# Sums of squares of attention heads 0 and 1: taken with one token per partition and spread by a diagonal matrix

## The edit

The narrow form of the sum of squares, its root and its spread are used for all four heads (`NARROW` from 2 to 0). With it go 11 idle products ahead of the narrow sum and 5 ahead of the spread, for heads 0 and 1 too. In step 9 the sum of head 1 is taken ahead of the step's fill. In steps 5 and 8 six idle products are made after the exponentials of the next step's first map. TensorE waits for the copy of the spread roots. ScalarE waits for the maximum last, where it waited for it first.

```diff
-        NARROW = 2
+        NARROW = 0
+        SUM_FIRST = 9
+        def osum_of(n):
+            hd, q = steps1[n]
+            return [("osum", hd - 1)] if hd and q == 1 else []
+        def fills_behind(n):
+            return [*osum_of(n), *plan[n][2]] if n == SUM_FIRST else [*plan[n][2], *osum_of(n)]
...
                 me.count(ins.then_inc(S("turns1").sem, 1), S("turns1"))
-                for use in plan[n][2]:
-                    fill(use)
-                if hd and q == 1:
-                    osum1(hd - 1)
+                if hd > NARROW and q == 3:
+                    eng.wait_ge(S("root_ready").sem, 2 * hd - NARROW)
+                for i, use in enumerate(fills_behind(n)):
+                    if n == 8 and i or n == 5 and use[0] == "osum":
+                        eng.wait_ge(S("exp1").sem, 2 * n + 3)
+                        idle_products(6, spare_b)
+                    if use[0] == "osum":
+                        osum1(use[1])
+                    else:
+                        fill(use)
...
-                    eng.wait_ge(S("negmax1").sem, S("negmax1").next(me))
                     if c == 0:
                         eng.wait_ge(S("turns1").sem, max(0, n - 1))
                         dst = rows1(n)
                     else:
                         eng.wait_ge(S("weights1").sem, max(0, n))
                         dst = other1
+                    eng.wait_ge(S("negmax1").sem, S("negmax1").next(me))
...
-                for use in plan[n][2]:
-                    fill(use)
-                if hd and q == 1:
-                    oroot1(hd - 1)
+                for use in fills_behind(n):
+                    if use[0] == "osum":
+                        oroot1(use[1])
+                    else:
+                        fill(use)
```

More of the change, by code:

```diff
@@ L517, in build @@
         for n, (hd, q) in enumerate(steps1):
-            for use in (*plan[n][0], *plan[n][1], *plan[n][2], *([("osum", hd - 1)] if hd and q == 1 else [])):
+            for use in (*plan[n][0], *plan[n][1], *fills_behind(n)):
                 if use[0] != "hy":
```

## What the kernel has to compute

```python
def _diff_attn(q, k, v, lam):
    s = jnp.einsum("bqhcd,bkhcd->bhcqk", q, k, preferred_element_type=jnp.float32) * (ATT_QK_DIM ** -0.5)
    p = jax.nn.softmax(s, axis=-1)
    w = p[:, :, 0] - lam * p[:, :, 1]
    return jnp.einsum("bhqk,bkhd->bqhd", w.astype(v.dtype), v)

def _diff_post(o, g, lam_init):
    o = _rmsnorm(o, g, SUBLN_EPS) * (1.0 - lam_init)
    return o.reshape(o.shape[0], o.shape[1], ATT_HEADS * ATT_V_DIM)

def _rmsnorm(x, g, eps=NORM_EPS):
    xf = x.astype(jnp.float32)
    y = xf * lax.rsqrt(jnp.mean(xf * xf, axis=-1, keepdims=True) + eps)
    return (y * g.astype(jnp.float32)).astype(x.dtype)
```

## The kernel as it stood

| | |
|---|---|
| time, median of 3 runs | 2495.95 us (2493.18 to 2498.01) |
| the profiled execution, its time | 2494.75 us |
| the profiled execution, its span | 2493.0 us |
| TensorE matmul busy | 2444.3 us, 98% |
| VectorE busy | 1703.9 us, 68% |
| ScalarE busy | 991.8 us, 40% |
| GpSimd busy | 164.0 us, 7% |
| chain that ended last | PE 84%, DVE 9%, ACT 3%, issue 2% |

### Its profile

One profiled execution on the slowest core, in us unless ns is written; L12 is line 12 of the kernel. 1 busy time (PEld: TensorE's weight loads), 2 busy tenths in 40 slices (PEclk: granted clock), 3 DMA queues, 4 the chain that ended last, 5 costly groups with the idle time before them and its releaser, 6 DMA issues.

```text
span 2493.0 us, 28302 instructions
## 1 busy us (share of the span) xinstructions
PE 2444.3 (98%) x11119; PEld 1963.5 (79%) x11119; DVE 1703.9 (68%) x2242; ACT 991.8 (40%) x1334; POOL 164.0 (7%) x236
## 2 busy tenths in 40 slices
PE   9999899999999999999999999999999999999998
PEld 7975368788888888888778788888877777888887
DVE  7985688865658855668987795545699886733334
ACT  4344344422432522334855442122348554422221
POOL 0101230100000000000100000000001000000000
PEclk9999999999999999999999999999999999999999
DMA  8521013555552455553211225554532112223222
GB/s 325 198 94 60 17 44 120 183 196 185 190 203 85 154 175 170 181 165 135 78 62 55 93 93 172 178 181 152 177 112 85 47 47 85 102 84 111 90 90 82
DMA packets 67147, 315.16 MB, mean 126 GB/s; under 512 B 7207, under 2 KB 14759, under 8 KB 45000
## 3 DMA queue, kind: packets, MB, share of 16 engines
q1 hardware_dynamic: 41672, 221.08, 25.6%
q0 software_dynamic: 25344, 92.29, 11.5%
HBM read 311.24 MB, written 2.10 MB: 126 GB/s over the span
## 4 chain that ended last, share of the span: by engine, by line
PE 84%; DVE 9%; ACT 3%; issue 2%; DMA 1%; POOL 0%; DVEq 0%; ACTq 0%
PE psum L792 23%; PE psum L793 23%; PE psum L794 23%; PE psum L1318 3%; PE psum L1043 2%; PE psum L1303 1%; PE psum L986 1%; PE psum L1099 1%; DVE w_lo L2099 1%; PE psum L1189 1%; DMA w_raw<-in_w 1%; PE psum L1374 1%; PE psum L1125 1%; DVE cols L2467 1%; DVE squares L1988 0%
## 5 line engine op out<-in xcount | busy, mean ns | idle before, releaser
L2099 DVE TENSOR_TENSOR w_lo<-w_raw,w_hi 128x2048 fp32r<-128x2048 f32 (+1 forms) x190 | 414.2, 2180 | 326.0 <-ACT w_hi L1506 323.5
L792 PE MATMUL psum<-x_hi,w_hi 128*128 128x512 f32 x1568 | 618.2, 394 | 3.5 <-DVE w_lo L2099 2.4
L793 PE MATMUL psum<-x_lo,w_hi 128*128 128x512 f32 x1568 | 610.9, 390 | 0.0
L794 PE MATMUL psum<-x_hi,w_lo 128*128 128x512 f32 x1568 | 610.8, 390 | 0.0
L1506 ACT ACTIVATE w_hi<-w_raw 128x2048 fp32r<-128x2048 f32 (+1 forms) x190 | 346.7, 1825 | 511.6 <-DMA w_raw<-in_w 510.7
L793 PE MATMUL psum<-hidden_lo,w_hi 128*128 128x512 f32 (+1 forms) x971 | 375.4, 387 | 0.0
L792 PEld LDWEIGHTS psum<-x_hi,w_hi 128*128 128x128 f32 x1568 | 294.7, 188 | 72.2 <-issue 4.5
L792 PE MATMUL psum<-hidden_hi,w_hi 128*128 128x512 f32 (+1 forms) x907 | 351.2, 387 | 0.0
L794 PE MATMUL psum<-hidden_hi,w_lo 128*128 128x512 f32 (+1 forms) x907 | 350.5, 386 | 0.0
L793 PEld LDWEIGHTS psum<-x_lo,w_hi 128*128 128x128 f32 x1568 | 294.8, 188 | 63.2 <-issue 3.1
L794 PEld LDWEIGHTS psum<-x_hi,w_lo 128*128 128x128 f32 x1568 | 294.8, 188 | 61.7
(11 more groups left out here) (498 smaller groups left out, 3464.2 us busy)
## 6 DMA issues: line engine op xcount, KB each, us to landing
w_raw<-in_w SPq DMA_DIRECT2D x160, 1024.0 KB, 4.9
ada_w<-in_ada POOLq DMA_DIRECT2D x158, 512.0 KB, 4.0
w_raw<-in_w SPq DMA_DIRECT2D x32, 704.0 KB, 4.1
big<-in_ada POOLq DMA_DIRECT2D x18, 512.0 KB, 7.0
big<-in_ada_first SPq DMA_DIRECT2D x8, 1024.0 KB, 16.3
extra<-in_w_uq SPq DMA_DIRECT2D x8, 384.0 KB, 3.3
residual<-in_xT SPq DMA_DIRECT2D x2, 1024.0 KB, 7.0
cond_row<-in_c_row SPq DMA_DIRECT2D x4, 512.0 KB, 4.7
```

The source lines that it names most:

```text
L792: mm(o, w_h, x_h, start=first, stop=False)
L793: mm(o, w_h, x_l, start=False, stop=False)
L794: return mm(o, w_l, x_h, start=False, stop=last)
L2099: v.tensor_tensor(wl[:, r, 0:n], raw[:, r, 0:n], wh[:, r, 0:n].bitcast(f32), ALU.subtract).then_inc(w_split.sem, 1)
```

## Forecast, written ahead of the run

No single engine bounds the attention steps, but a chain from scores to transpose, with TensorE on most of it. -2.3 (reciprocal) - 2.6 (table load) - 3.9 (clock) + 6.5 (products, spreads) is about -2.3 us: 2493.5 us, range 2486 to 2501.

## Timing with the edit

The edit hardly moved the run time (+0.39%).

The changed kernel takes 2503.72 us, median of 6 runs (2502.61 to 2505.52), against 2494.33 us, median of 6 runs of the kernel before on the same chip (2493.18 to 2498.01). The ratio is 1.0039 with a 95% interval of 1.0029 to 1.005: 9.4 us slower.

What follows compares the result with a forecast made beforehand.

Steps and rivals of the forecast that it cites:

- half of TensorE's new work falls into time in which it waited anyway: Heads 0 and 1: of 13.2 us of idle products and spreads, about half fills TensorE waits; 6.5 us delays the next scores.
- The clock: Around the old sums of heads 0 and 1, granted 0.66 and 0.62: staying at 2.4 GHz gives back 3.9 us.
- The reciprocals: VectorE, heads 0 and 1: two wide reciprocals of 3.35 us go; only head 1's is on the chain, gaining 2.3 us.
- The table load: ScalarE loads the exponentials' table, 1.28 us, while the maximum is still being taken; counted twice on the chain, 2.6 us.
- a case for the other side: Heads 0 and 1: products and spreads precede awaited scores, clock falls, table loads stay; about 2504 us, no chance of its own.

## Review

### Why the prediction was wrong

The forecast was 2493.5 us, 2486 to 2501; 2503.7 us were measured. The main cause of the 9.4 us is the idle products (matmuls of ones that nobody reads) that come with the narrow roots of heads 0 and 1, 11 ahead of each sum and 5 ahead of each spread: with the 22 taken out alone, the kernel took 2497.5 us (ratio 1.0015 to the kernel before, against 1.0039 for the change), and with all 32 out 2495.6 us (1.0006, interval 0.9996 to 1.0016). The 22 are worth 6.0 us by these ratios, clear of the intervals; the other 10 are within them, and stand at 2.1 us in the traces. With the wide roots put back alone, and every other edit kept, the kernel took 2492.2 us (0.9999).

- **The failed step: half of TensorE's new work falls into time in which it waited anyway.** The forecast had 13.2 us of idle products and spreads and let only 6.5 us push the scores back. The size of the work was nearly right (12.0 us more of idle products in the trace, 2.4 us more of spreads), its place was not. TensorE works in order, and the products stand straight in front of scores for which the maximum, the exponential and the weights wait. In the trace of the changed kernel nearly all of the new work is on the chain of waits (the work that ended last, followed back from each piece to what released it): 3.80 us for the 17 products ahead of head 0's sum, 1.53 us for 6 in step 8, 2.69 us for the 11 ahead of head 1's sum, and 1.38 us of products and 0.88 us of spread for each of the two heads, 12.5 us together. The 3.1 us of idle time that was to take some of it up was before the old sum of head 1. With the sum ahead of the fill that wait was gone, and another had come behind the sum, 1.67 us for the table load and the root. With the fill put back ahead of the sum, the wait of 3.08 us was back, but the products stand behind it in the program and not in it; they took 5.03 us there, at a granted clock of 0.50, and the kernel took 2502.0 us. In neither order did the products fill it. To be on the chain is not yet a loss: the 12 products that are not part of the narrow form, 6 in step 5 and 6 in step 8, are on it too, and the kernel with the wide roots, which keeps them, lost nothing by them. There the clock came back in exchange (1.00 from 228 to 244 us, where it was 0.89 before, and 1.00 from 272 to 276 us, where it was 0.57).
- **The clock.** 3.9 us were to come back from two stretches at a granted clock of 0.66 and 0.62. The first did come back (1.00). The second moved on: 0.63 from 290 to 302 us, behind the wait just named. Over 228 to 300 us the mean clock rose only from 0.91 to 0.93. And what came back did not need the 11: without them the first stretch was at 1.00 as well.
- **The reciprocals.** 2.3 us were to be saved by head 1's short reciprocal. VectorE's work did shrink as forecast, by 4.6 us in these instructions (6.7 us of wide reciprocals gone, 1.7 of diagonal pieces and 0.4 of short reciprocals more, against 4.5 forecast), and the wide one did leave the chain (3.37 us before). But head 1's finish, which multiplies by the roots, now waits for the copy of its spread roots, and came onto the chain in its place, 3.73 us on VectorE from 313.68 us, directly ahead of a maximum.
- **The table load.** 2.6 us were to come from the maximum being waited for last, so that ScalarE loads the exponentials' table while the maximum is still being taken. Nothing came: in the changed kernel the load for head 0 starts at 237.92 us, after the maximum that ends at 237.84, as in the kernel before (236.27, after 236.22), and all four such loads together waited 10.6 us for VectorE. In both orders of ScalarE's waits the load stood behind all of them. The load took 1.283 us each time. The Trainium skill, "ScalarE: Activation LUTs", section "What ACT_TABLE_LOAD costs", gives the same 1283 ns and 1380 ns of drain besides. No drain is seen here: the root starts 1.30 us after its load does (287.25 and 288.55), and without the 11 products the same load starts 0.03 us after ScalarE's copy before it has ended (282.51 and 282.48).
- **The sum.** Forecast: 2.3 us off for the reciprocal, 2.6 for the table load, 3.9 for the clock, and 6.5 us more for the products and spreads. In the traces the stretch went 1.1 us longer from step 5 to 6, 3.3 from 6 to 7, -0.3 and -1.0 in the next two, 2.4 from 9 to 10, 2.1 from 10 to 11 and 0.9 in the rest: 8.5 us. The forecast also named a case for the other side, about 2504 us: the products and spreads stand in front of scores, the clock falls anyway and the table loads stay where they were. Its time is the measured one, and its reasons held for the idle products and the table loads, and only partly for the clock. That the number is so close is in part luck: it takes off 2.3 us for the reciprocal, whose place on the chain head 1's finish took, and 3.1 us of idle time, which took up none of the products.

What was not settled: how much of the last 1.5 us or so the spreads cost. With the spreads of heads 0 and 1 left out (their roots not spread), with the 11 still in, the kernel took 2501.8 us: each trip was 3.3 us shorter in the trace, and 3.6 us were given back one step later, by VectorE's late finish of head 1 and a clock of 0.63.

### What to carry to other kernels

Idle products are only free where TensorE has nothing to do before its next wait ends, or where the clock that they hold gives as much back; put in front of scores that another engine waits for, each costs its full time (0.22 to 0.28 us here at the full clock, 0.46 at half), even though TensorE also waits elsewhere in the same step. A wait takes them up only if they stand ahead of it in the program; behind it they are added to it. Before copying such a filler to more places, ask whether the clock is low at the new place at all: six products ahead of the first sum held it here, and the eleven more bought nothing. And when a piece leaves the chain (a reciprocal), look for what will then be last: here the spread's copy, which a shared PSUM bank puts between two fills.

### What the runs showed of the hardware

The granted clock is not fixed by the work of a step alone. The kernel without the 11 products ahead of each sum and the kernel without these and the 5 ahead of each spread do the same in steps 8 and 9, up to 1.2 us apart in time; the first was granted 0.69 from 284 to 288 us, the second 0.50:

```profile
284.00:288.00 4.00, 3.87 (x7) 1.53 (x8) 1.53 (x3) 0.28 (x2) 0.00 (x0) 0.69 0.00 0
```

```profile
284.00:288.00 4.00, 4.00 (x7) 1.34 (x6) 0.69 (x1) 0.00 (x0) 0.00 (x0) 0.50 0.00 0
```

Steps 9 to 10 took 13.05 us in the one and 14.03 us in the other. The fill and the first scores behind the wait took 1.12 and 1.70 us in the first, 2.07 and 2.00 us in the second. So about 1 us of a comparison like this is the clock's, and differences of that size in one trace say nothing by themselves.
